# Merge gates of a decoder layer as Strassen block products instead of plain block products

## What was changed

The two later gates of two neighbouring feature chunks form a *unit*: 8 units, in the order of chunk pairs, dil and nsa in turn. A unit's output is cut into 2 x 2 blocks (two feature chunks, two token halves), and so is the product's inner dimension of 1024 (two halves of 4 chunks). Its 8 block products of 4 matmuls each become 7 (P1 to P7), with operands that are sums of blocks: 4 sums of x blocks, once, and 4 sums of weight blocks for each unit, all on VectorE. ScalarE copies P1 out of PSUM, VectorE forms the unit's four results in 7 additions (U2, C11, U3, V, C22, C21, C12), and ScalarE applies the sigmoid in place to each. Products rotate through PSUM banks 0 to 5. The branch projections of the unit before are cut into four parts (feature chunk, token half) in banks 6 and 7, and stand between the gate products. The first tile's mix now has both halves of `w_out` columns inside the loop over k, and waits for the last branches ahead of k = 6 only. A few semaphores are merged with others, which makes room for the new ones. The diff, cut to its core:

```diff
+PRODUCTS = ("P1", "P6", "P2", "P7", "P5", "P4", "P3")
+SUMS = ("U2", "C11", "U3", "V", "C22", "C21", "C12")
+BANK_READ = {"P6": "U2", "P2": "C11", "P7": "U3", "P5": "C22", "P4": "C21", "P3": "C12"}
+BRANCH_PARTS = ((0, 0), (1, 1), (1, 0), (0, 1))
...
     t = []
-    t += [("gate", (0, b)) for b in (1, 2)]
-    for c in range(KC):
-        if c + 1 < KC:
-            t += [("gate", (c + 1, b)) for b in (1, 2)]
-        t += [("branch", (c, b)) for b in (1, 2)]
...
+        weight_sums = [view(34808 + 1536 * i, 3, 4, P) for i in range(2)]
+        x_sums = [view(o, 4, HALF) for o in (46336, 50176, 47488, 12800)]
+        partial = [view(o, 3, HALF) for o in (48640, 37880)]
+        sig = [view(20856 + 1152 * i, 2, 2, HALF) for i in range(2)]
...
+        def gate_block(u, f, k_half):
+
+            w = gate_w[u // 2]
+            return w[:, 4 * k_half:4 * k_half + 4, u % 2, f * P:(f + 1) * P]
+
+        def x_block(k_half, t_half):
+            return xT[:, 4 * k_half:4 * k_half + 4, t_half * HALF:(t_half + 1) * HALF]
+
+        def unit_bank(u, name):
+
+            return ps[:, (7 * u + PRODUCTS.index(name)) % 6, 0:HALF]
+
+        def unit_operands(u):
+
+            sums = weight_sums[u % 2]
+            return {"P1": (gate_block(u, 0, 0), x_block(0, 0)), "P2": (gate_block(u, 0, 1), x_block(1, 0)),
+                    "P3": (sums[:, 2], x_block(1, 1)), "P4": (gate_block(u, 1, 1), x_sums[3]),
+                    "P5": (sums[:, 0], x_sums[0]), "P6": (sums[:, 1], x_sums[1]),
+                    "P7": (gate_block(u, 1, 0), x_sums[2])}
+
+        def wait_product(eng, u, name):
+            eng.wait_ge(unit_product, 7 * u + PRODUCTS.index(name) + 1)
+
+        def wait_sum(eng, u, name):
+            eng.wait_ge(unit_added, 7 * u + SUMS.index(name) + 1)
+
+        def branch_bank(k):
+            return ps[:, 6 + k % 2, 0:HALF]
...
-            sp.wait_ge(later_filled, lat["gate", (3, 2)] + 1)
+            sp.wait_ge(unit_product, 7 * 4)
             sp.dma_start(w_out, A["w_out"][0].rearrange("(k p) c -> p k c", p=P)).then_inc(w_out_in, 16)
 
 
-            sp.wait_ge(later_filled, lat["branch", (KC - 1, 2)] + 1)
-            later_emptied(sp, "branch", (KC - 1, 2))
+            sp.wait_ge(branch_added, 4 * N_UNITS)
...
+            def unit_gate_product(u, name):
+
+                was = 7 * u + PRODUCTS.index(name) - 6
+                if was >= 0 and was % 7 == 0:
+                    pe.wait_ge(part_kept, was // 7 + 1)
+                elif was >= 0:
+                    wait_sum(pe, was // 7, BANK_READ[PRODUCTS[was % 7]])
+                lhs, rhs = unit_operands(u)[name]
+                for k in range(4):
+                    mm = nc.tensor.matmul(unit_bank(u, name), lhs[:, k, :], rhs[:, k, :], start=(k == 0), stop=(k == 3))
+                mm.then_inc(unit_product, 1)
+
+            def branch_part(v, x):
+
+                f, h = BRANCH_PARTS[x]
+                c = 2 * (v // 2) + f
+                w, y, chunks = ((w_dil, ydilT, 2), (w_nsa, ynsaT, 4))[v % 2]
+                if 4 * v + x >= 2:
+                    pe.wait_ge(branch_gated, 4 * v + x - 1)
+                for k in range(chunks):
+                    mm = nc.tensor.matmul(branch_bank(x), w[:, k, c * P:(c + 1) * P], y[:, k, h * HALF:(h + 1) * HALF],
+                                          start=(k == 0), stop=(k == chunks - 1))
+                mm.then_inc(branch_product, 1)
+
+            for u in range(N_UNITS):
+                pe.wait_ge(gate_w_in[u // 2], 32)
+                unit_gate_product(u, "P1")
+                pe.wait_ge(x_summed, 2)
+                pe.wait_ge(weights_summed, 4 * u + 2)
+                unit_gate_product(u, "P6")
+                if u == 1:
+                    pe.wait_ge(merge_w_in, 48)
+                if u:
+                    branch_part(u - 1, 0)
+                unit_gate_product(u, "P2")
+                pe.wait_ge(x_summed, 3)
+                pe.wait_ge(weights_summed, 4 * u + 3)
+                unit_gate_product(u, "P7")
+                if u:
+                    branch_part(u - 1, 1)
+                unit_gate_product(u, "P5")
+                if u:
+                    branch_part(u - 1, 2)
+                pe.wait_ge(x_summed, 4)
+                unit_gate_product(u, "P4")
+                if u:
+                    branch_part(u - 1, 3)
+                pe.wait_ge(weights_summed, 4 * u + 4)
+                unit_gate_product(u, "P3")
+            for x in range(4):
+                branch_part(N_UNITS - 1, x)
+            pe.wait_ge(unit_added, 7 * N_UNITS)
...
-                if kind == "gate":
-                    c, b = a
-                    pe.wait_ge(gate_w_in[c // 2], 32)
-                    w = gate_w[c // 2]
-                    mm = feature_major(n, lambda k: w[:, k, b - 1, c % 2 * P:(c % 2 + 1) * P], KC, xT)
-                elif kind == "branch":
-                    c, b = a
-                    pe.wait_ge(merge_w_in, 48)
-                    w, y = ((w_dil, ydilT), (w_nsa, ynsaT))[b - 1]
-                    mm = feature_major(n, lambda k: w[:, k, c * P:(c + 1) * P], (2, 4)[b - 1], y)
-                elif kind == "mix":
...
+                        pe.wait_ge(w_out_in, 16)
+                        part = [token_product(n, a, h, lambda k: mT[:, k], lambda k, h: w_out[:, k, 512 * h:512 * h + 512], KC)
+                                for h in range(2)]
+                        for k in range(KC):
+                            if k % 2 == 0 and k >= KC - 2:
+                                pe.wait_ge(branch_added, 4 * N_UNITS)
+                            elif k == 0:
+                                pe.wait_ge(branch_added, 4 * (N_UNITS - 2))
+                            for h in range(2):
+                                mm = part[h](k)
+                    else:
...
+            for u in range(N_UNITS):
+                if u >= 2:
+                    wait_sum(act, u - 2, "C11")
+                wait_product(act, u, "P1")
+                nc.scalar.copy(partial[u % 2][:, 2], unit_bank(u, "P1")).then_inc(part_kept, 1)
+                for x, whole in enumerate(("C11", "C22", "C21", "C12")):
+                    wait_sum(act, u, whole)
+                    f, h = BRANCH_PARTS[x]
+                    part = sig[u % 2][:, f, h]
+                    nc.scalar.activation(part, part, ACT.Sigmoid).then_inc(gate_sigmoid, 1)
...
-                if kind == "gate":
-                    c, b = a
-                    x = 2 * c + b - 1
-                    if x >= 2:
-
-                        act.wait_ge(dve_later, l_owner[lat["branch", (c - 1, b)]][1])
-                    last = nc.scalar.activation(halves(sig[x % 2]), pair(n)[:, :, 0:HALF], ACT.Sigmoid)
...
+            def x_sum(i):
+
+                first, second = ((x_block(0, 1), x_block(0, 0)), (x_block(1, 1), x_sums[0]),
+                                 (x_block(1, 1), x_block(0, 1)), (x_block(1, 0), x_sums[1]))[i]
+                if i == 1:
+                    dve.wait_ge(x_summed, 1)
+                v.tensor_tensor(x_sums[i], first, second, ALU.subtract).then_inc(x_summed, 1)
+
+            def weight_sum(u, i):
+
+                if i == 0:
+                    dve.wait_ge(gate_w_in[u // 2], 32)
+                else:
+                    dve.wait_ge(weights_summed, 4 * u + i)
+                if u >= 2 and i != 2:
+                    wait_product(dve, u - 2, ("P5", "P6", None, "P3")[i])
+                sums = weight_sums[u % 2]
+                out, first, second, op = ((sums[:, 0], gate_block(u, 1, 0), gate_block(u, 1, 1), ALU.add),
+                                          (sums[:, 1], sums[:, 0], gate_block(u, 0, 0), ALU.subtract),
+                                          (gate_block(u, 1, 0), gate_block(u, 0, 0), gate_block(u, 1, 0), ALU.subtract),
+                                          (sums[:, 2], gate_block(u, 0, 1), sums[:, 1], ALU.subtract))[i]
+                v.tensor_tensor(out, first, second, op).then_inc(weights_summed, 1)
+
+            def unit_sum(u, name):
+
+                low, high, kept = (partial[u % 2][:, x] for x in range(3))
+                out, first, product, before = {
+                    "U2": (low, kept, "P6", None), "C11": (sig[u % 2][:, 0, 0], kept, "P2", None),
+                    "U3": (high, low, "P7", "U2"), "V": (low, low, "P5", "U3"),
+                    "C22": (sig[u % 2][:, 1, 1], high, "P5", "U3"), "C21": (sig[u % 2][:, 1, 0], high, "P4", "U3"),
+                    "C12": (sig[u % 2][:, 0, 1], low, "P3", "V")}[name]
+                wait_product(dve, u, product)
+                if name == "U2":
+                    dve.wait_ge(part_kept, u + 1)
+                if before:
+                    wait_sum(dve, u, before)
+                v.tensor_tensor(out, first, unit_bank(u, product), ALU.add).then_inc(unit_added, 1)
+
+            def branch_part(w, x):
+
+                f, h = BRANCH_PARTS[x]
+                c = 2 * (w // 2) + f
+                g = sig[w % 2][:, f, h]
```

(140 more changed lines are left out.)

## What the kernel has to compute

```python
def merge_branches(parts, y_conv, y_dil, y_nsa, w_bc, w_bd, w_bn, w_o):
    g = jax.nn.sigmoid(parts['merge_gate'])
    g = g.reshape(g.shape[:-1] + (3, D_MODEL))
    m = g[..., 0, :] * (y_conv @ w_bc) + g[..., 1, :] * (y_dil @ w_bd) + g[..., 2, :] * (y_nsa @ w_bn)
    return m @ w_o
```

## Where the time went without the edit

| what | value |
|---|---|
| time, median of 3 runs | 1304.41 us (1304.23 to 1305.19) |
| span of the profiled execution | 1301.3 us |
| TensorE (PE) busy | 1256.9 us, 97% |
| VectorE (DVE) busy | 338.5 us, 26% |
| ScalarE (ACT) busy | 228.5 us, 18% |
| mean granted TensorE clock | 0.989 |
| share of line 1011 (gate, branch and other feature-major matmuls) in the chain that ended last | 32% |
| DMA, mean over the span | 167 GB/s |

### One profiled run, no edit

How to read it: one execution, slowest core, us unless ns; L and a number is a source line. 1 busy time by engine, 2 the same in 40 slices (tenths; PEclk the granted TensorE clock), 3 DMA queues, 4 the chain that set the end, 5 groups by cost and what they waited for, 6 DMA issues and landing times.

```text
span 1301.3 us, 16012 instructions
## 1 busy us (share of the span) xinstructions
PE 1256.9 (97%) x6395; PEld 776.3 (60%) x6395; DVE 338.5 (26%) x1004; ACT 228.5 (18%) x550; POOL 103.3 (8%) x170
## 2 busy tenths in 40 slices
PE   7999999999989999999999999999999999999976
PEld 5777667778766666767677777444544433333432
DVE  2130001301066774222201111354411101011116
ACT  1000100000157875233200000001001101000002
POOL 1000001002040003030000000000120101010021
PEclk9999999999999999999999999999899999999997
DMA  9973233451222005553390300630368999999924
GB/s 279 124 147 70 85 124 108 122 123 52 99 75 65 2 2 175 165 172 99 100 256 1 129 1 1 232 128 33 144 212 335 346 378 392 432 404 429 385 82 169
DMA packets 92897, 217.13 MB, mean 167 GB/s; under 512 B 19360, under 2 KB 67424, under 8 KB 86517
## 3 DMA queue, kind: packets, MB, share of 16 engines
q1 hardware_dynamic: 78934, 179.78, 39.0%
q0 software_dynamic: 13888, 36.31, 11.0%
HBM read 192.28 MB, written 22.17 MB: 165 GB/s over the span
## 4 chain that ended last, share of the span: by engine, by line
PE 91%; DVE 4%; DMA 2%; ACT 1%; issue 1%; SPq 1%; POOL 0%; DVEq 0%; ACTq 0%; POOLq 0%
PE ps L1011 32%; PE ps L1462 13%; PE ps L638 10%; PE ps L1316 7%; PE ps L1471 7%; PE ps L1065 5%; PE ps L1146 3%; PE ps L1181 3%; PE ps L1157 3%; PE ps L1102 1%; PE ps L1251 1%; DMA arena<-c_pick_dram 1%; PE ps L1440 1%; PE ps L1291 1%; PE ps L1600 1%
## 5 line engine op out<-in xcount | busy, mean ns | idle before, releaser
L1011 PE MATMUL ps<-arena 128*128 128x288 f32 x1696 | 415.6, 408 | 1.8 <-issue 0.8
L1011 PEld LDWEIGHTS ps<-arena 128*128 128x128 f32 x1696 | 322.4, 191 | 91.9 <-issue 1.3
L1462 PE MATMUL ps<-arena 128*32 128x512 f32 (+2 forms) x896 | 167.4, 594 | 0.9 <-DVE arena L2321 0.9
L638 PE MATMUL ps<-arena 128*128 128x512 f32 (+3 forms) x456 | 152.4, 545 | 1.9 <-DVE arena L2283 1.7
L1462 PEld LDWEIGHTS ps<-arena 128*32 128x32 f32 (+2 forms) x896 | 58.2, 129 | 106.7 <-issue 106.3
L638 PEld LDWEIGHTS ps<-arena 128*128 128x128 f32 (+1 forms) x456 | 67.3, 173 | 81.9 <-issue 78.4
L1316 PE MATMUL ps<-arena 128*128 128x288 f32 x384 | 99.0, 408 | 0.0
L1471 PE MATMUL ps<-arena 128*32 128x512 f32 (+2 forms) x448 | 85.1, 595 | 1.8 <-DVE arena L2324 1.8
L1316 PEld LDWEIGHTS ps<-arena 128*128 128x128 f32 x384 | 70.5, 190 | 20.0 <-issue 2.8
L1065 PE MATMUL ps<-arena 128*128 128x384 f32 (+1 forms) x192 | 63.9, 494 | 0.0
L1146 PE MATMUL ps<-arena 64*128 64x256 f32 (+4 forms) x288 | 54.9, 435 | 3.9 <-DVE arena L1989 3.7
(11 more groups left out here) (273 smaller groups left out, 853.7 us busy)
## 6 DMA issues: line engine op xcount, KB each, us to landing
arena<-expert_w_gate_dram SPq DMA_DIRECT2D x16, 2048.0 KB, 12.3
arena<-expert_w_up_dram SPq DMA_DIRECT2D x16, 2048.0 KB, 12.4
arena<-expert_w_down_dram SPq DMA_DIRECT2D x16, 2048.0 KB, 13.6
arena<-w_in_dram SPq DMA_DIRECT2D x7, 1536.0 KB, 7.6
arena<-w_in_dram SPq DMA_DIRECT2D x10, 1024.0 KB, 12.0
y_d<-arena POOLq DMA_DIRECT2D x12, 512.0 KB, 10.8
arena<-x_prompt_dram SPq DMA_DIRECT2D x8, 512.0 KB, 9.1
arena<-w_in_dram SPq DMA_DIRECT2D x2, 2048.0 KB, 36.1
```

The costliest lines, as they stand in the source:

```text
L638: return lambda k: nc.tensor.matmul(product_rows(n, i, h)[:, 0:w], lhs(k)[:, i * P:i * P + m], rhs(k, h), start=(k == 0), stop=(k == chunk ...
L1011: mm = nc.tensor.matmul(bank(n, b)[:, 0:HALF], lhs(k), rhs[:, k, b * HALF:(b + 1) * HALF], start=(k == 0), stop=(k == chunks - 1))
L1462: mm = nc.tensor.matmul(ps[rows, up_bank(p, j), :], xgT[p % 3][:, k, rows], matrix(r, j)[:, k, :], start=(k == 0), stop=(k == KC - 1))
```

## On the chip

New time over old: 0.9894, so faster.

| | before | after |
|---|---|---|
| time, median | 1304.32 us (1304.1 to 1305.19, 4 runs) | 1289.95 us (1288.85 to 1292.97, 4 runs) |
| ratio, 95% interval | 1 | 0.9894 (0.988 to 0.9909) |
| the same, timed a second time | 1304.07 us (1301.37 to 1308.12, 9 runs) | 1290.21 us (1284.9 to 1291.61, 5 runs), 0.9879 (0.9859 to 0.99) |
| span of the traced execution | 1301.3 us | 1289.0 us |
| VectorE busy | 338.5 us | 392.5 us |

The kernel is about 14 us faster, 1.1%. Helper lines have moved: what was L1011 in the stretch is now L1409 (gate products) and L1420 (branch products), L2282 and L2283 became L2267 and L2270, L638 is L645, L1387 is L1475, L2151 is L2331.

The account below looks back on a forecast made before the run. TensorE was taken to bound the changed stretch. Gains of 15.5 (matmuls), 0.6 (halved last operations) and 0.4 us (hand-over) sum to 16.5, less a few tenths for new waits: 1304.4 - 16.4 = 1288.0 us, range 1285.5 to 1293.

Parts of the forecast that it names:

- The saved matmuls: Gate and branch stretch, bound by TensorE: 32 fewer matmuls at 0.485 us save 15.5 us, all on the path.
- The sums on VectorE: Each unit: sums and branch steps take 9.6 us of VectorE beside 19.4 us of TensorE, so they should hide.
- The way to 1315 us: Slower case: 19 ordered VectorE steps a unit cost 1.2 us each, 182 us replacing 171.7; chance of slower 0.02.
- The halved last operations and the hand-over: End of the branches: two half-width VectorE operations return about 0.6 us; the 0.44 us hand-over before the last task goes.
- The filled wait given back: Before the mix: TensorE's 1.73 us wait is filled, but transposes await the load-bound norm, so the gain is mostly returned.
- The rest moves up as a whole: Everything else in the kernel simply comes earlier, with a few tenths taken off the 16.5 us sum for new waits.
- a few tenths for new waits: Whole kernel: deduction from the 16.5 us sum of gains, leaving 16.4 us to subtract from 1304.4.

## Review

### Why the prediction was right, and where it was off

The prediction was 1288.0 us (1285.5 to 1293), and 1289.95 us were measured: a gain of 14.4 us instead of 16.4.

**The saved matmuls: right.** The step was that the stretch is bound by TensorE, and that 32 of 352 matmuls at 0.485 us are 15.5 us on the path. This is the main cause of the outcome. With the changed kernel's sums, order and overlap all kept and only one block product of each unit computed twice, the stretch grew from 155.40 to 170.92 us, by 15.52 us, and the kernel took 1305.73 us, 1.0017 of the kernel before (1.0003 to 1.0031). The price of one had been read from the trace of the kernel before. The page "FP8 and Floating Point Precision" of the Trainium skill says under "TensorE Precision Notes" that true fp32 takes four passes through the array. By that page, 288 columns, four passes and 2.4 GHz would give an estimate of 0.480 us, and the trace agrees at 0.485 us.

**The sums on VectorE: right.** Forecast were 9.6 us of VectorE for each unit beside 19.4 us of TensorE. VectorE was busy 73.22 us in the 155.40, that is 9.15 us a unit, and TensorE never waited for it in that stretch. VectorE even stood 4.2 us waiting for gate weights inside its sums, which cost TensorE nothing either. Two groups of VectorE's operations in the kernel after, first the unit sums, then the weight sums (busy time, mean ns of one, then idle before):

```profile
L2258 DVE TENSOR_TENSOR arena<-arena,ps 128x288 f32<-128x288 f32 x56 | 24.7, 453 | 51.8 <-PE ps L1409 51.8
L2243 DVE TENSOR_TENSOR arena<-arena 128x512 f32<-128x512 f32 x32 | 21.9, 685 | 4.3 <-DMA arena<-w_in_dram 4.2
```

453 and 685 ns stand where 0.45 and 0.7 us were estimated. The way to 1315 us, 1.2 us for each step, did not come: VectorE mostly waited for TensorE, not the reverse.

**The halved last operations and the hand-over: right.** 0.6 us were forecast because the last two operations of VectorE are half as wide, and 0.4 us for a short wait ahead of the last branch products. With one block product of each unit computed twice and the rest of the change kept, the way from the first gate product to the first transposes took 842.57 - 648.61 = 193.96 us, 1.02 us less than the 844.93 - 649.95 = 194.98 us before. With the mix made to wait for all branches, TensorE waited 1.13 us in front of it and not 1.73: the 0.6 us alone.

**The filled wait given back: right.** It was said that the 1.73 us gained before the mix would mostly be returned, because the layer norm of the first tile waits for loads that are issued at the end of the branches. The wait before the transposes went from 0.53 to 2.05 us: 1.52 of 1.73 us came back. With the norm's small loads issued ahead of the large ones, this wait was gone; with the overlap taken out, it was 0.18 us. Up to these transposes the gain is 18.03 - 1.52 = 16.51 us, where 16.5 was forecast. That it meets the forecast to the digit is in part luck: in a second trace of the changed kernel the norm began 0.74 us later behind the branches (17.24 us against 16.50), the wait was 2.79 us, and the gain 194.98 - (830.39 - 651.18) = 15.77 us.

**"The rest moves up as a whole": wrong, and this is the step that missed.** Only "a few tenths for new waits" were set aside. Behind the longer wait TensorE's granted clock fell from 1.00 to 0.50 (1.2 GHz) and the next 32 records took 15.70 us instead of 14.00: 1.7 us. It did so in both traces of the changed kernel (waits of 2.05 and 2.79 us), and it did not in the four where the wait was at most 0.53 us, was filled with two products nobody reads, or was not there. The filled one proves less than it seems, as the loads landed earlier there and only about 1.1 us of idling (an estimate from its rows) were filled. And a wait of 2.02 us with eight products a unit was not followed by a fall. So at this place the clock fell only behind a wait of 2 us or more, and not behind each of them; that the wait is the cause is argued and not shown. "TensorE: Matmul & The Clock Gate" of the Trainium skill tells under "HAM oscillation — how this bites in real kernels" of a kernel whose waits for a DMA, of about 3 to 5 us, let the clock gate throttle, so that the next matmuls start slow. The waits here are shorter; behind two of the three the clock fell, behind one it did not.

A second fall cost 1.5 us at the router, whose wait is the same before and after (2.84 and 2.87 us); its products took 2.15 us before and 3.66 us after. It stood in all five traces with seven products a unit and in neither of the two with eight (before, and the product put back). Why is open, as nothing in the change touches that wait. From the first expert product to the end it took 0.56 us longer; there the first 32 records of the final combination took 16.48 us instead of 15.67.

So of the 16.5 us, 1.7 and 1.5 us went into these two falls and 0.6 us into the rest in the traced executions (spans 12.3 us apart, with the start 0.38 us later). By the medians 2 us are missing. The executions differ: timed again, the changed kernel took 1290.21 to 1291.61 us in three runs at a mean granted clock of 0.986, and 1284.9 and 1285.46 us in two at 0.990; both traces are of runs at the lower clock. The three variants without the fall behind the transposes (small loads first, no overlap, wait filled) each have a median of about 1287.4 us, 2.5 us under the changed kernel's, but times of one kernel spread over 4 to 11 us and the intervals overlap. So the missing 2 us are read from the traces; the times alone do not show them.

### What to carry to other kernels

Where TensorE is busy without a gap and VectorE idles, doing seven block products in place of eight is worth the matmuls of the eighth at full price, if the sums of a unit take less time than its products (9.15 against 19.4 us here) and each bank is read before its turn comes again. Follow a filled wait to the next one: if both hang on the same load, it only moves. And one long wait may cost more than two short ones of the same sum: behind 1.73 and 0.53 us the clock stayed at 1.00, behind 2.05 and 2.79 us it fell, though not behind 2.02 us in another kernel. Here the small loads ahead of the large ones gave 3.8 us by the trace, with two lines moved.

### What the runs showed of the hardware

- An fp32 product of 288 columns leaves two records and costs 0.485 us at full clock, whether its stationary block comes from loaded weights or from a sum that VectorE wrote just before.
- Waits of 2.0 to 2.9 us were followed by a fall of the clock to 0.50 in some executions and not in others: 2.05 and 2.79 us yes, 2.02 us no; at the router 2.84 us yes and no in different kernels.
- With the loads behind the branches issued in the same order, VectorE's norm could begin 15.54 to 17.24 us after the last branch addition, over six traces; with the two 8 KB loads ahead of the four of 512 KB it was 10.37 us.
- The clock also fell with no wait in front: behind 40 records of 16 columns it was 0.50 from 926 to 930 us in the kernel before and from 913 to 917 us in the changed one, with TensorE busy throughout.
- VectorE busy in 47% of the stretch instead of 14%, reading the same arena, did not slow TensorE's products: 84 records in 20.00 us in both kernels, first before, then after.

```profile
700.00:720.00 20.00, 20.00 (x84) 15.68 (x83) 3.02 (x4) 1.30 (x2) 0.00 (x0) 1.00 0.00 1
```

```profile
700.00:720.00 20.00, 20.00 (x84) 15.68 (x83) 10.49 (x22) 2.24 (x6) 0.00 (x0) 1.00 0.00 1
```
